# Four modulation units of the second layer moved from its attention pairs to the stretch between the layers

### What is the reference?

```python
mod = (jax.nn.silu(cvec) @ w + b)[:, None, :]           # w: 1024 x 6144, for c and for c_ctx
sh_a, sc_a, g_a, sh_f, sc_f, g_f = jnp.split(mod, 6, axis=-1)
h = x * (1.0 + sc_a) + sh_a
z = h @ w_in[l]                                          # 12 units of 256 columns
ya, yb, yc = mlstm(z), window_attention(z), neighbourhood_attention(z)
x = LayerNorm(ALPHA * x + g_a * (concat(ya, yb, yc) @ w_out[l]))
h = x * (1.0 + sc_f) + sh_f
x = LayerNorm(ALPHA * x + g_f * moe(h))                  # top 2 of 32 experts
```

### What does the change do?

In the order of loads, layer 1's modulation units 8 and 9 now follow its projection unit 0 directly, and units 10 and 11 follow projection unit 1; all four go to slots 4 and 5. TensorE takes units 8 and 9 before the three `combined` tiles and units 10 and 11 after them, before it turns tile 0. In pairs 3 and 5 of layer 1 it takes none, and the pairs after them take the units that are left in the same order as before.

```diff
+BETWEEN = 4
...
             if l == 0:
                 first = [(l, "ada", u) for j in range(PAIRS) for u in (j, PAIRS + j)]
                 units = first[0:2] + units[0:1] + first[2:4] + units[1:2] + first[4:] + units[2:]
+            if l == DEPTH - 1:
+                early = [(l, "ada", u) for u in range(ADA0, ADA0 + BETWEEN)]
+                rest_in = [u for u in units if u not in early]
+                units = rest_in[0:1] + early[0:2] + rest_in[1:2] + early[2:] + rest_in[2:]
...
                 if u[1] == "out" and u[2] < RING - STREAM:
                     slots = (STREAM + u[2],)
+                if l == DEPTH - 1 and u in early:
+                    slots = range(STREAM, RING)
                 n = min(slots, key=lambda k: busy_until[k])
...
                 def first_two():
 
+                    fill(fill1, 2)
                     for t in range(DIAG_TILES):
                         combined(l - 1, t)
+                    fill(fill1, BETWEEN - 2)
                     turned_rows(0)
...
-                    if i < MOD_READ and (i % 2 == 1 or i >= PAIRED):
+                    if i < MOD_READ and (i % 2 == 1 or i >= PAIRED) and not (l > 0 and i in (3, 5)):
                         fill(fill1, 1 if i >= PAIRED else 2)
```

### What did one profiled run look like?

One profiled execution on the slowest core, in us unless ns is written; L12 is line 12 of the kernel. 1 busy time (PEld: TensorE's weight loads), 2 busy tenths in 40 slices (PEclk: granted clock), 3 DMA queues, 4 the chain that ended last, 5 costly groups with the idle time before them and its releaser, 6 DMA issues.

```text
span 1518.6 us, 24817 instructions
## 1 busy us (share of the span) xinstructions
PE 1396.1 (92%) x9441; PEld 1072.4 (71%) x9441; DVE 620.4 (41%) x1473; ACT 338.6 (22%) x853; POOL 340.1 (22%) x455
## 2 busy tenths in 40 slices
PE   6999999898998999998799999999889889999964
PEld 5888899675788766564488899976578776656441
DVE  1121435578368321221263134548757842211117
ACT  1211211564201111110042121236431111111102
POOL 0100006542141311211010000744325221211101
PEclk9999999999999999999899999999999989999987
DMA  9420231676816999999832122347561599999984
GB/s 379 138 69 33 94 84 60 218 277 241 322 51 265 367 395 419 420 417 418 317 109 95 66 73 70 96 138 259 202 243 61 198 359 389 420 418 418 418 308 174
DMA packets 79716, 360.63 MB, mean 237 GB/s; under 512 B 20800, under 2 KB 24208, under 8 KB 46064
## 3 DMA queue, kind: packets, MB, share of 16 engines
q1 hardware_dynamic: 43632, 294.76, 49.0%
q0 software_dynamic: 19840, 44.63, 8.3%
q10 hardware_dynamic: 16128, 19.66, 4.3%
HBM read 346.49 MB, written 32.11 MB: 249 GB/s over the span
## 4 chain that ended last, share of the span: by engine, by line
PE 80%; DVE 7%; DMA 6%; issue 4%; ACT 1%; SPq 1%; ACTq 0%; DVEq 0%; POOLq 0%
PE bank L1160 22%; PE bank L1525 16%; PE bank L1396 8%; PE bank L1546 7%; DMA ring<-in_w_exp 4%; PE bank L965 2%; PE bank L1144 2%; PE bank L868 2%; PE bank L1319 2%; PE bank L1506 2%; PE bank L1293 2%; PE bank L1106 1%; PE bank L1418 1%; PE bank L1109 1%; PE bank L891 1%
## 5 line engine op out<-in xcount | busy, mean ns | idle before, releaser
L1160 PE MATMUL bank<-ring,hT 128*128 128x256 f32 (+1 forms) x1600 | 340.5, 373 | 1.1 <-DVE z L2264 1.1
L1160 PEld LDWEIGHTS bank<-ring,hT 128*128 128x128 f32 x1600 | 293.1, 192 | 38.1 <-issue 1.6
L1525 PE MATMUL bank<-z,att 128*64 128x256 f32 (+2 forms) x960 | 177.3, 393 | 15.1 <-DMA ring<-in_w_exp 14.6
L1525 PEld LDWEIGHTS bank<-z,att 128*64 128x64 f32 (+2 forms) x960 | 117.5, 150 | 54.0 <-DMA ring<-in_w_exp 15.6
L1396 PE MATMUL bank<-ring,hT 128*128 128x256 f32 x640 | 141.9, 380 | 1.7 <-ACT hT L1856 1.1
L1396 PEld LDWEIGHTS bank<-ring,hT 128*128 128x128 f32 x640 | 120.2, 190 | 17.6 <-issue 2.0
L2717 DVE TENSOR_TENSOR att<-att,bank 128x256 f32<-128x256 f32 x36 | 15.2, 421 | 266.6 <-ACT att L1945 266.6
L3048 POOL DMA_INDIRECT expert_rows<-att,cur x36 | 37.1, 1030 | 354.4 <-DVE att L2730 341.9
L1525 PE MATMUL bank<-ring,att 128*64 128x256 f32 (+2 forms) x672 | 113.3, 399 | 1.8 <-ACT att L1938 1.8
L2264 DVE COPY z<-bank 128x512 f32<-128x512 f32 (+3 forms) x35 | 20.1, 578 | 173.6 <-PE bank L1160 173.6
L1525 PEld LDWEIGHTS bank<-ring,att 128*64 128x64 f32 (+2 forms) x672 | 69.8, 142 | 19.6 <-ACT att L1938 2.2
(11 more groups left out here) (401 smaller groups left out, 2340.4 us busy)
## 6 DMA issues: line engine op xcount, KB each, us to landing
z<-in_w_exp SPq DMA_DIRECT2D x74, 1024.0 KB, 21.7
ring<-in_w_exp SPq DMA_DIRECT2D x72, 1024.0 KB, 19.0
ring<-in_w_ada SPq DMA_DIRECT2D x41, 1024.0 KB, 6.4
ring<-in_w_in SPq DMA_DIRECT2D x24, 1024.0 KB, 5.0
hT<-in_w_exp SPq DMA_DIRECT2D x24, 1024.0 KB, 23.1
att<-in_w_exp SPq DMA_DIRECT2D x12, 1024.0 KB, 19.2
ring<-in_w_out SPq DMA_DIRECT2D x8, 1024.0 KB, 10.5
z<-expert_rows ACTq DMA_DIRECT2D x16, 512.0 KB, 8.9
```

What stands on the lines that cost most here:

```text
L1160: last = eng.matmul(bk[:, i * UN:i * UN + nw], hTv[:, k, t * P:(t + 1) * P], w[:, k, 0:nw], start=(k == 0), stop=(k == KD - 1))
L1525: last = eng.matmul(bank[2 + j][c * m_:(c + 1) * m_, u * DE:(u + 1) * DE], rows, wv[c][k // 4][:, k % 4, :], start=(k == 0), stop=(k == KD ...
```

### How long did it take before?

| | before |
|---|---|
| timed runs, median | 1519.37 us |
| profiled execution, its own time | 1520.41 us |
| its span, mean granted clock | 1518.6 us, 0.967 |
| TensorE busy | 1396.1 us (92%) |
| VectorE, ScalarE, GpSimd busy | 620.4, 338.6, 340.1 us |
| chain that ended last | TensorE 80%, VectorE 7%, DMA 6% |
| projection units (`ring<-in_w_in`), issue to landing | 5.0 us, 1024 KB each |
| modulation units (`ring<-in_w_ada`), issue to landing | 6.4 us, 1024 KB each |
| first projection unit of layer 1 issued at | 738.21 us |

### What was predicted before the run?

TensorE was taken to set the time around the change, with VectorE the next limit in the pairs. Stall and unit work +15.6, clock +1, pairs -2 summed to +14.6, so 1534.0 us, 1528 to 1538 in 8 of 10 cases.

### Did it help?

The edit cost 1.2% of the run time.

The changed kernel takes 1536.2 us (median of 4 runs, 1535.27 to 1537.73) against 1519.53 us of the kernel before: ratio 1.0119, interval 1.01 to 1.0137. The prediction was 1534.0 us, slower. The span of the profiled execution went from 1518.6 to 1535.2 us, the mean granted clock from 0.967 to 0.962.

What follows compares the result with a forecast made beforehand.

Steps and rivals of the forecast that it cites:

- The main cause: Between the layers: units 10 and 11, queued behind projection unit 1's 24.0 us wait, delay tile 0's turning; +15.6 us.
- The landing of the units: Sync queue after about 762.5 us: first unit lands 5.0 us after issue, next ones 2.5 us apart.
- The first two units: Units 8 and 9 between the layers: about 1.4 of 2.1 MB fit spare transfer time; expert rows pushed back 1.7 us.
- foretold to stand 13.7 us for the units: After the combined tiles at 760.5 us: TensorE waits some 13.7 us for units 10 and 11, then works 1.9.
- The clock at the units: At TensorE's long stall before tile 0's turning: the granted clock drops, costing +1 us.
- The pairs gave nothing: Pairs 3 and 5: of 3.9 us of units taken out, only 2 us gained, VectorE being the next limit.
- The strongest way to the other side: Between the layers: units 10 and 11 there by 760.5 us, kernel 1517.4 us; chance of over 0.2% faster 0.04.

### Why was the prediction right, and which of its terms were off?

**The outcome.** 1534.0 us was predicted and 1536.2 measured, against 1519.53 before. The main cause is the one it named: units 10 and 11 stand in the sync queue behind projection unit 1, which waits there for the last expert rows of the layer before, and TensorE was made to take them before it turns tile 0. In the changed kernel the queue's wait ended at 765.97 us, unit 11 landed at 775.9, and the turning began at 777.54 instead of 760.51. With the loads left as they are and TensorE taking the two units behind the first two projection units, the kernel took 1524.88 us, 6.2 above the kernel before beside it instead of 16.7: the misplaced wait is worth some 10 us.

**The landing of the units.** The sum had 5.0 us to the first landing and 2.5 us for each of the next two, 10.0 in all. Measured from the queue's release to unit 11: 775.93 - 765.97 = 9.96 us. Right.

**The first two units were not cheap.** This is the step that failed. The prediction read 272 GB/s just before the rows as room for 1.4 of the 2.1 MB of units 8 and 9, and counted 1.7 us of delay for the rest. It passed over the share beside that rate: the transfer engines were 0.89 busy in the same 5 us. In the changed kernel the last rows landed some 3.5 us later (queue released at 765.97 instead of about 762.5), and the third combined tile ended 5 us later (765.65 instead of 760.67). The two transfers hold the last expert scatter, 9.38 us to landing instead of 4.0, and ScalarE issues the row loads only when it has landed, at 749.20 instead of 743.95. In between the transfers fell to 64 GB/s (748 to 750 us): the spare time was not used up, it only came later.

With only units 8 and 9 between the layers the turning was 5.2 us late. With them issued after the scatter it was 5.1 us late, though the scatter was back at 3.9 us; with them issued behind the rows it was on time, and the kernel took 1519.87 beside 1517.32 us. So the cause is the bytes ahead of the rows, not the moved work of TensorE and not the held scatter as such: 2.1 MB at 0.42 MB per us are 5.0 us, and the combined tiles began 13.3 to 13.7 us after the scatter's start in all four kernels with 2.1 MB ahead, 18.5 us in the one with 4.2 MB, and 8.2 us before. A lower rate in some slices of a chain of transfers is no room that another transfer can use for nothing. The Trainium skill, "DMA: Bandwidth & Descriptors", section "Queues, rings and completion order", says that a DMA engine serves the queues it has work for in turn, a packet at a time; the 9.38 us of a scatter of 0.3 MB beside the two units agree with that, and no run here shows the packets one by one.

**The clock took away what TensorE could have won back.** In the kernel before, the three combined tiles took 12.5 us from the first matmul to the end (748.19 to 760.67 us), with waits of 0.84 and 0.63 us for rows between them. With the rows late there were no such waits, and at a clock of 1.00 the 24 matmuls would have taken some 10.7 us (an estimate from 16 in 7.10 us). In the changed kernel they took 12.14 us, and 12.3 to 12.7 in the three other kernels with 2.1 MB ahead, because the granted clock had fallen to 0.50 after TensorE had stood 3.2 us and more. So some 1.4 to 2 of the 5 us at the turning hang on the clock; whether the rows of the later tiles would have been there for a faster TensorE isn't shown.

**Why the total still came out.** In the changed kernel the 5 us before the combined tiles' end are mostly hidden: TensorE was foretold to stand 13.7 us for the units and stood 7.78 and 0.56, since it came to them later. Only the rows' last landing counts, 3.5 us later where 1.7 was foretold. Against that, the work behind unit 11's landing was one unit at 1.6 us, not two at 1.9 and 1 us for the clock. So the turning was foretold for 777.1 us and came at 777.54: 1.8 us too little and 1.3 us too much, which nearly cancel by luck. The 2.1 us by which the loss was larger than foretold are about the 2 us that the pairs were to give and didn't.

**The clock at the units.** Foretold +1 us for the long stall. After the 7.78 us gap the units took 1.94 and 1.69 us instead of 1.07, so about 1.5 us, part of it hidden by the wait between them. Right in kind; the fall in the combined tiles was not foreseen.

**The pairs gave nothing.** Foretold was a gain of 2 us of the 3.9 taken out; measured 0.14 us. VectorE was busy 3.79 of 4 us there before as after, so TensorE's free time became a wait of 1.65 us for ScalarE, which itself had waited for VectorE, and then the granted clock fell to 0.56 and 0.59 for 8 us. In the kernel before it stayed at 1.00 in the same place, with the fills. How the 3.9 us divide between wait and clock isn't separated. A run with the four units left out altogether, so with nothing added between the layers, shows the same gap (1.69 us) and the same fall (0.50). The five other kernels in which pair 3 takes no units show both too: gaps of 1.61 to 1.72 us, then 0.50. The Trainium skill, "TensorE: Matmul & The Clock Gate", section "HAM oscillation — how this bites in real kernels", describes a matmul loop in which TensorE waits for a transfer before each tile and starts each tile at the lower clock. The trace agrees that idle gaps cost the clock, at 0.56 after 2 of 4 us idle; but the waits here are for ScalarE and shorter than those of that example, and for this kernel the trace decides.

**The strongest way to the other side** was that the units land by 760.5 us after all. With them ahead of the queue's wait TensorE does find them there and waits for none, and the kernel still took 1528.97 beside 1518.7 us, because the expert rows come later: TensorE waited 8.25 us for them instead of 3.34. None of the orders that were tried was faster than the kernel before.

### What carries over to other kernels?

Before work is moved into a gap, ask what the gap waits for. This one waited for transfers, and the moved work brought its own megabytes ahead of them. Read the rate of the transfers together with the share of time in which their engines are busy: 272 GB/s at 0.89 was hardly room. Read the issue order of the queue as a program: whatever stands behind a wait lands after it, however idle the slot is. And filler work in a stage that another engine limits may be free where it stands: here taking it out gained nothing that could be measured, and the clock fell.

### What did the runs show of the hardware?

- Two 1 MB loads of the sync queue issued 1 us ahead of a 0.3 MB scatter of another queue took it from 4.0 to 9.4 us to landing (9.1 to 9.2 in three more runs). With two loads issued once it had landed it took 3.9.
- 2.1 MB issued ahead of the expert rows made the first tile's rows usable 5.1 to 5.5 us later, whether issued before the scatter (three kernels) or after it (one); 4.2 MB made it 10.3 us.
- After TensorE had stood 3.30 us for the rows, in the kernel that takes units 10 and 11 later, the granted clock was 0.50 in 750 to 754 us, and a matmul of the combined tiles took up to 1190 ns there, against a median of 592.
- In the pairs of the changed kernel, TensorE stood 1.65 us and was busy 2.01 us in 4; the granted clock was 0.56 in the next 4 us, 0.59 in the 4 after, and back at 1.00 in the 8 behind these.
